# New key rows of a hybrid decoder step: 32x32 block transposes on the vector engine and stores in 128-byte runs, in place of a GpSimd join, TensorE transposes and a copy

### What is the reference?

```python
h = rmsnorm(x, pre_w)
proj = jnp.einsum('btd,de->bte', h, w_in)          # 1088 tokens, 1024 -> 4096 columns, float32
q_sb, k_sb, v_sb, g_sb, q_dl, k_dl, v_dl, g_dl = split(proj)
o_sb = stick_breaking_prompt(q_sb, k_sb, v_sb, sb_b)   # 8 heads of 64
o_dl = combine of dilated_prompt(q_dl, k_dl, v_dl, ...)  # 8 heads of 64
y = x + rmsnorm(mix_out(o_sb, g_sb, o_dl, g_dl, ...) @ w_out, post_w)
return y, k_sb, v_sb, k_dl, v_dl                    # and the same for the sample tokens
```

### What does the change do?

The `TK` units, `join_k`, their semaphores and the copy out of the bank are gone. Behind `k_lo`, VectorE transposes the K chunk straight from its projection bank into `stage`, in 32x32 blocks; only then is the bank freed. Block row x of a block (32 partitions) then holds 32 of the 128 columns for every token, so SyncE stores a chunk with four DMAs of 384 (or 256) runs of 128 bytes, and for the sample tokens with eight more. `stage_out` counts more DMAs, and a chunk's transpose waits for the store that last read its half of `stage`. As a phase now has an odd number of small units, `turn_bank` gets the parity of the phase.

```diff
-UNITS = _units([("K", 0), ("K", 1), ("TK", 0), ("K", 2), ("Q", 0), ("Q", 1), ...
+UNITS = _units([("K", 0), ("K", 1), ("K", 2), ("Q", 0), ("Q", 1), ...
-for _group, _behind, _k in ((("TK", 1), ("Q", 0), 1), (("TK", 2), ("Q", 0), 6), (("M", 0), ("K", 0), 6), (("M", 1), ("K", 2), 4)):
+for _group, _behind, _k in ((("M", 0), ("K", 0), 6), (("M", 1), ("K", 2), 4)):
...
+STORED = (64 + 192 + 16, 64 + 16 + 32)
...
-            return sc_bank[:, 2 + TURNS[name].index(item) % 2, :]
+            return sc_bank[:, 2 + (TURNS[name].index(item) + odd) % 2, :]
...
             def store_rows(ph, br, i, kind, j):
...
+                if kind == "K":
+                    sp.wait_ge(big_free, big_no(ph, ("K", j)) + 1)
+                    hold(sp, "sp")
+                    for x in range(4):
+                        cols = bass.ds(i * P + 32 * x, 32)
+                        own = stage[32 * x:32 * x + 32, j % 2].rearrange("p b c -> p (b c)")
+                        dst = rows_p[br][0][c0:c0 + n_p, cols].rearrange("(b p) c -> p b c", p=32)
+                        sp.dma_start(dst, own[:, 0:n_p].rearrange("p (b c) -> p b c", c=32)).then_inc(stage_out[j % 2], 16)
+                        for a in range(2 if j == 2 else 0):
+                            dst = rows_s[br][0][4 * a:4 * a + 4, :, cols]
+                            sp.dma_start(dst, own[:, n_p + 32 * a:n_p + 32 * a + 32]).then_inc(stage_out[j % 2], 16)
+                    return
...
                     if kind == "K":
-                        ins = ve.tensor_tensor(k_lo[br][:, c0:c0 + n_p], src[:, 0:n_p], k_hi[br][:, c0:c0 + n_p].bitcast(F32),
-                                               ALU.subtract)
+                        ve.tensor_tensor(k_lo[br][:, c0:c0 + n_p], src[:, 0:n_p], k_hi[br][:, c0:c0 + n_p].bitcast(F32), ALU.subtract)
                         if j == 2:
                             ve.tensor_copy(kept(1), tail)
-                            ins = ve.tensor_copy(turn[:, j % 2, n_p:n_all], tail)
+                        stored = {0: 0, 1: 0, 2: 64}[j]
+                        if not (isinstance(ph, int) and ph == 0 and stored == 0):
+                            dve.wait_ge(stage_out[j % 2], STORED[j % 2] * ph + stored)
+                        ins = ve.transpose(stage[:, j % 2].rearrange("p b c -> p (b c)")[:, 0:n_all], src[:, 0:n_all])
...
-                    elif kind == "TK":
...
-                        ins = ve.tensor_copy(stage[:, j % 2, 0:nb, :].rearrange("p b c -> p (b c)"), src[:, 0:n_p])
-                        if j == 2:
-                            ins = ve.tensor_copy(stage[0:NSAMP, j % 2, 2, :], src[0:NSAMP, 2 * P:3 * P])
...
-            def join_k(ph, br, j):
-                c0, n_p, _ = CHUNKS[j]
-                pool.wait_ge(big_free, big_no(ph, ("K", j)) + 1)
-                if not before(ph, 1):
-                    pool.wait_ge(gate_mul, 3 * ph)
-                gp.tensor_tensor(turn[:, j % 2, 0:n_p], k_hi[br][:, c0:c0 + n_p].bitcast(F32),
-                                 k_lo[br][:, c0:c0 + n_p].bitcast(F32), ALU.add).then_inc(turn_set, 1)
```

More of the change, by code:

```diff
@@ L56, in _units @@
     return [(g, k) for g in order for k in range(NK if g[0] in TILE else 1)]
-UNITS = _units([("K", 0), ("K", 1), ("TK", 0), ("K", 2), ("Q", 0), ("Q", 1), ("Q", 2), ("V", 0), ("V", 1), ("TV", 0),
+UNITS = _units([("K", 0), ("K", 1), ("K", 2), ("Q", 0), ("Q", 1), ("Q", 2), ("V", 0), ("V", 1), ("TV", 0),
                 ("V", 2), ("TV", 1), ("G", 0), ("TV", 2), ("G", 1), ("G", 2)])
-for _group, _behind, _k in ((("TK", 1), ("Q", 0), 1), (("TK", 2), ("Q", 0), 6), (("M", 0), ("K", 0), 6), (("M", 1), ("K", 2), 4)):
+for _group, _behind, _k in ((("M", 0), ("K", 0), 6), (("M", 1), ("K", 2), 4)):
     UNITS.insert(UNITS.index((_behind, _k)) + 1, (_group, 0))
@@ L198, in turn_order @@
 def turn_order(name):
-    out = [("T" + k, j) for k in "K" for j in range(3)] if name == "first" else []
+    out = []
     for s in range(NS):
@@ L341, in hymba_step @@
         small_done = sem("small_done")
-        tk_set = sem("tk_set")
         tv_set = sem("tv_set")
@@ L347, in hymba_step @@
         gate_mul = sem("gate_mul")
-        turn_set = sem("turn_set")
         stage_v = sem("stage_v")
@@ L429, in row_tile, with turn_bank @@
             return work[:, ROW_OFF[h, n]:ROW_OFF[h, n] + P * (n + 1)]
-        def turn_bank(name, item):
-            return sc_bank[:, 2 + TURNS[name].index(item) % 2, :]
+        def turn_bank(name, item, odd):
+            return sc_bank[:, 2 + (TURNS[name].index(item) + odd) % 2, :]
         def phase_of(kind, i):
@@ L485, in store_rows @@
             def store_rows(ph, br, i, kind, j):
[L487 to L493, removed]
                 c0, n_p, _ = CHUNKS[j]
                 nb = n_p // P
+                if kind == "K":
[10 more added lines that the diff above has]
+                    return
+                m = 3 + j
+                sp.wait_ge(stage_v, 3 * ph + j + 1)
+                hold(sp, "sp")
                 cols = bass.ds(i * P, P)
-                dst = rows_p[br][kv][c0:c0 + n_p, cols].rearrange("(b p) c -> p b c", p=P)
+                dst = rows_p[br][1][c0:c0 + n_p, cols].rearrange("(b p) c -> p b c", p=P)
                 sp.dma_start(dst, stage[:, m % 2, 0:nb, :]).then_inc(stage_out[m % 2], 16)
                 if j == 2:
-                    dst = rows_s[br][kv][:, :, cols]
+                    dst = rows_s[br][1][:, :, cols]
                     sp.dma_start(dst, stage[0:NSAMP, m % 2, 2, :]).then_inc(stage_out[m % 2], 16)
@@ L514, in projection_traffic @@
                                 if u[1] == (NK - 1 if u[0][0] in TILE else 0)]:
-                    if kind in ("TK", "TV"):
-                        store_rows(ph, br, i, kind, j)
-                    elif kind in TILE and j == 0:
+                    if kind in TILE and j == 0:
                         if TILE[kind] < 2:
@@ L523, in projection_traffic @@
                             load_tile(ph + 1, nxt[0], nxt[1], KINDS[TILE[kind] - 2])
+                    if kind in ("K", "TV"):
+                        store_rows(ph, br, i, kind, j)
             sp.dma_start(x_in[0], xp[0:P]).then_inc(x_loaded[0], 16)
@@ L625, in _ @@
             for b in range(2):
-                sp.wait_ge(stage_out[b], 64 * 8)
+                sp.wait_ge(stage_out[b], STORED[b] * 8)
             sp.wait_ge(big_done, NBIG * 7 + 9)
@@ L670, in _, with project @@
             mm = nc.tensor.matmul
-            def project(ph, units, name, before_name=None):
+            def project(ph, units, name, before_name=None, odd=0):
                 for unit in units:
@@ L678, in project @@
                     if kind not in TILE:
-                        small_group(2 * NPAIR if name == "last" else ph, kind, j, name, before_name)
+                        small_group(2 * NPAIR if name == "last" else ph, kind, j, name, before_name, odd)
                         continue
@@ L707, in bank_free @@
                     pe.wait_ge(low_set, NSTEPS * (ph - 1) + j + 1)
-                elif what == "TK":
-                    pe.wait_ge(tk_set, 3 * ph + j + 1)
                 elif what == "TV":
@@ L713, in bank_free, with small_group @@
                     pe.wait_ge(rooted, 4 * (ph - 1) + 2 * j + 1)
-            def small_group(ph, kind, j, name, before_name):
+            def small_group(ph, kind, j, name, before_name, odd=0):
                 if name is None:
@@ L723, in small_group @@
                     bank_free(ph, name, before_name, TURNS[name].index((kind, j)))
-                    out = turn_bank(name, (kind, j))
+                    out = turn_bank(name, (kind, j), odd)
                 if kind == "M":
@@ L728, in small_group @@
                     return
-                m = j + (3 if kind == "TV" else 0)
+                m = j + 3
                 n_p = CHUNKS[j][1]
[L731 to L735, removed]
+                pe.wait_ge(big_free, big_no(ph, ("V", j)) + 1)
                 for b in range(3):
@@ L783, in score, with turn_rows @@
                             last.then_inc(scored, 1)
-            def turn_rows(ph, k, name, before_name):
+            def turn_rows(ph, k, name, before_name, odd):
                 h, g, c = STEPS[k]
@@ L790, in turn_rows @@
                 bank_free(ph, name, before_name, TURNS[name].index(("T", k)))
-                bank = turn_bank(name, ("T", k))
+                bank = turn_bank(name, ("T", k), odd)
                 for x in range(step_columns(k) // P):
@@ L892, in attention @@
                     if first == 0 and s % 2 == 0:
-                        turn_rows(ph, s // 2, units, units_before)
+                        turn_rows(ph, s // 2, units, units_before, 1 - br)
                     for off, p in pieces_at(s):
@@ L896, in attention @@
                             score(*row_of(kind, i, off), p)
-                    project(ph, SHARE[units][s], units, units_before)
+                    project(ph, SHARE[units][s], units, units_before, 1 - br)
```

(25 more changed lines are left out.)

### Where does the old version spend its time?

How to read it: one execution, slowest core, us unless ns; L and a number is a source line. 1 busy time by engine, 2 the same in 40 slices (tenths; PEclk the granted TensorE clock), 3 DMA queues, 4 the chain that set the end, 5 groups by cost and what they waited for, 6 DMA issues and landing times.

```text
span 915.2 us, 16525 instructions
## 1 busy us (share of the span) xinstructions
PE 831.0 (91%) x5614; PEld 730.5 (80%) x5614; DVE 585.4 (64%) x1172; ACT 469.9 (51%) x913; POOL 329.2 (36%) x279
## 2 busy tenths in 40 slices
PE   3999989999988999997989999998988679999966
PEld 2888879999877998986879989888867557777744
DVE  5657876675787767676776775778668834353331
ACT  6526554543665554446554543666547643443330
POOL 2335544221465432335454221455401722332212
PEclk9999989999999999998999999999989789999997
DMA  8131212132212121331113132213026645676301
GB/s 273 41 109 39 62 33 82 37 93 75 67 33 86 33 63 33 108 100 34 52 54 88 31 94 79 62 30 89 9 84 205 205 142 185 198 215 214 127 24 46
DMA packets 112359, 83.11 MB, mean 91 GB/s; under 512 B 7890, under 2 KB 106450, under 8 KB 112018
## 3 DMA queue, kind: packets, MB, share of 16 engines
q1 hardware_dynamic: 110610, 69.46, 25.3%
q10 hardware_dynamic: 1664, 12.58, 4.1%
HBM read 64.98 MB, written 25.43 MB: 99 GB/s over the span
## 4 chain that ended last, share of the span: by engine, by line
PE 64%; issue 15%; POOL 7%; ACT 6%; DVE 6%; DMA 1%; POOLq 0%; SPq 0%; ACTq 0%; DVEq 0%
PE proj_bank L693 11%; PE proj_bank L695 10%; PE proj_bank L694 10%; PE sc_bank L921 10%; PE sc_bank L781 5%; PE sc_bank L796 5%; POOL work L1642 3%; PE o_bank L816 3%; PE o_bank L817 3%; POOL w_hi L1608 2%; PE proj_bank L823 2%; PE o_bank L878 2%; POOL w_lo L1610 1%; PE sc_bank L727 1%; DVE split L1388 1%
## 5 line engine op out<-in xcount | busy, mean ns | idle before, releaser
L693 PE MATMUL proj_bank<-h_hi,w_hi 128*128 128x384 f32 (+1 forms) x768 | 278.7, 363 | 0.0
L695 PE MATMUL proj_bank<-h_hi,w_lo 128*128 128x384 f32 (+1 forms) x768 | 254.6, 331 | 0.0
L694 PE MATMUL proj_bank<-h_lo,w_hi 128*128 128x384 f32 (+1 forms) x768 | 254.0, 331 | 0.0
L1388 DVE TENSOR_TENSOR split<-sc_bank,split 128x512 fp32r<-128x512 f32 (+1 forms) x160 | 101.5, 635 | 113.6 <-ACT split L1079 112.9
L693 PEld LDWEIGHTS proj_bank<-h_hi,w_hi 128*128 128x128 f32 x768 | 147.4, 192 | 19.2 <-issue 15.9
L1079 ACT ACTIVATE split<-sc_bank 128x512 fp32r<-128x512 f32 (+1 forms) x160 | 87.9, 550 | 125.3 <-PE sc_bank L796 122.7
L1642 POOL TENSOR_TENSOR work<-work 128x896 f32<-128x896 f32 (+7 forms) x64 | 92.7, 1451 | 164.5 <-DVE work L1434 164.5
L694 PEld LDWEIGHTS proj_bank<-h_lo,w_hi 128*128 128x128 f32 x768 | 147.7, 192 | 1.9 <-issue 1.9
L695 PEld LDWEIGHTS proj_bank<-h_hi,w_lo 128*128 128x128 f32 x768 | 146.7, 191 | 0.0
L796 PE MATMUL sc_bank<-consts,work 128*128 128x128 f32 x576 | 93.2, 281 | 20.3 <-ACT work L1100 13.6
L816 PE MATMUL o_bank<-split,v_st 128*128 128x256 f32 x320 | 87.9, 296 | 19.7 <-DVE split L1388 19.5
(11 more groups left out here) (141 smaller groups left out, 1377.0 us busy)
## 6 DMA issues: line engine op xcount, KB each, us to landing
w_raw<-in_w_in_dram SPq DMA_DIRECT2D x64, 256.0 KB, 2.9
out_dram<-stage SPq DMA_DIRECT2D x32, 192.0 KB
work<-in_x_prompt_dram SPq DMA_DIRECT2D x8, 512.0 KB, 8.7
tables<-in_c_prompt_table_dram ACTq DMA_DIRECT2D x8, 512.0 KB, 4.1
out_dram<-in_cache_k_dil_dram ACTq DMA_DIRECT2D x8, 512.0 KB, 4.3
out_dram<-in_cache_v_dil_dram ACTq DMA_DIRECT2D x8, 512.0 KB, 4.0
kc<-in_cache_k_sb_dram SPq DMA_DIRECT2D x64, 64.0 KB, 1.9
vc<-in_cache_v_sb_dram SPq DMA_DIRECT2D x64, 64.0 KB
```

What stands on the lines that cost most here:

```text
L693: mm(o, w_hi[s][:, k, :], h_hi[:, k, c0:c0 + n_all], start=(k == 0), stop=False)
L694: mm(o, w_hi[s][:, k, :], h_lo[:, k, c0:c0 + n_all], start=False, stop=False)
L695: last = mm(o, w_lo[s][:, k, :], h_hi[:, k, c0:c0 + n_all], start=False, stop=(k == NK - 1))
L1388: ve.tensor_tensor(a_lo[:, k % 2, 0:n], turn_bank(name, ("T", k))[:, 0:n], a_hi[:, k % 2, 0:n].bitcast(F32), ALU.subtract).then_inc(low_se ...
```

### How fast was the old version?

| | before |
|---|---|
| profiled execution's own span | 915.2 us |
| median of three timed runs | 915.52 us |
| PE busy | 831.0 us, 91% |
| DVE busy | 585.4 us, 64% |
| ACT busy | 469.9 us, 51% |
| POOL busy | 329.2 us, 36% |
| PE busy in 270 to 349 us, about one phase | 75.76 of 79 us |
| PE busy in 664 to 915 us | 211.53 of 251 us |
| chain that ended last | PE 64%, issue 15%, POOL 7%, ACT 6%, DVE 6% |

### What was expected?

TensorE, busy 91% of the span, was taken to set the time. Removing 24 transpose groups gives 9.4 us, less about 1 us for softmax waits, other terms nothing net or hidden: 907 us, range 901 to 912.5.

### Faster or slower?

Change in run time: -1.7%.

The changed kernel takes 900.68 us (four runs, 899.51 to 902.07) against 915.84 us (four runs, 915.5 to 916.18) on the same chip: a ratio of 0.9831, with a 95% interval of 0.9816 to 0.9846.

What follows compares the result with a forecast made beforehand.

Steps and rivals of the forecast that it cites:

- 24 groups of three transposes at 0.39 us: On TensorE, three groups in each of eight phases removed, 0.39 us from first load to first load: 9.4 us gained.
- 1 us for new waits on the softmax chain: On TensorE, slots of the remaining units shift a little and some gain may return as waits: about 1 us off.
- 24 us off the critical engine: GpSimd loses 24 joins of 1.0 us, about 24 us, letting subtractions and weight splits there start earlier.
- What leaves TensorE's queue comes off the end almost one for one: TensorE, 91% busy, sets the time; other engines' work counts only as far as it makes TensorE wait.
- VectorE's transpose: VectorE swaps 24 copies of 0.55 us for 24 transposes of the same sizes, about equal time: nothing net.
- The four times as many short stores: Stores go from 8,704 to 34,816 runs, near 7 us a phase over all queue engines, expected to be hidden.
- the way to a slower one: Slow short writes delay VectorE's third-chunk transpose and weight loads; 2 us lost per phase, about 922 us; slower: 0.07.
- The shifted slots of the remaining units: Projection units shift a little over the slots, perhaps returning some gain as softmax waits; about 1 us taken off.
- the queue's mean of 33 ns: Store queue: each of 26,000 more packets priced at about 33 ns, some 55 us of all engines together.

### Why the direction was right and the size wrong

The forecast was a gain of about 8.5 us: 24 groups of three transposes at 0.39 us taken from TensorE, less 1 us for new waits on the softmax chain (the steps from scores to probabilities, which TensorE then turns). The kernel went from 915.84 to 900.68 us, a gain of 15 us. The main cause is another one than the forecast's: **the joins on GpSimd had held up a chain that TensorE waits for, and their removal is worth two thirds of the gain by itself.** With only the joins taken out of the kernel before, and every key transpose left on TensorE, the time fell to 0.9885 of before; the whole change gives 0.9831. With the joins put back into the changed kernel as dead work, whose result nothing reads, it returned to 0.9998 of before, with no key transpose on TensorE.

**The step that failed: "24 us off the critical engine".** The forecast counted GpSimd's joins as work beside the engine that sets the time. It said that the subtractions and weight splits (into high and low parts) there would start earlier without them, but put no time to it, and its only term for the softmax chain was 1 us of new waits, which has the wrong sign. The timeline of GpSimd, busy 36% of the span, in a stick-breaking phase of the kernel before shows what that left out. Columns: start us, length us, engine, line, operation, and in brackets the idle time before it and what ended it:

```profile
280.71 0.74 POOL L1626 TENSOR_TENSOR turn<-k_hi,k_lo 128x256 f32<-128x256 f32 x1 [2.01 <-DVE turn L1285]
281.40 0.62 POOL L1608 CAST w_hi<-w_raw 128x512 fp32r<-128x512 f32 x1
282.10 1.29 POOL L1610 TENSOR_TENSOR w_lo<-w_raw,w_hi 128x512 fp32r<-128x512 f32 x1
283.33 1.81 POOL L1608 CAST w_hi<-w_raw 128x512 fp32r<-128x512 f32 x1
285.22 1.29 POOL L1610 TENSOR_TENSOR w_lo<-w_raw,w_hi 128x512 fp32r<-128x512 f32 x1
286.46 1.55 POOL L1642 TENSOR_TENSOR work<-work 128x640 f32<-128x640 f32 x1
```

The third join (L1626) stood 2.01 us until VectorE had emptied the bank of the third K chunk. The four weight splits came behind it, and behind them the subtraction of the running sum (L1642). The scan on VectorE that this subtraction needs ran from 282.56 us for 2.17 us, so it was ready at 284.73 us; the subtraction began at 286.46, 1.73 us late. ScalarE and TensorE then waited for it:

```profile
288.11 0.63 ACT L1093 ACTIVATE work<-work 128x512 f32<-128x512 f32 x1 [2.44 <-POOL work L1642]
...
289.77 0.72 ACT L1100 ACTIVATE work<-work 128x640 f32<-128x640 f32 x1
```

```profile
290.55 0.94 PE L796 MATMUL sc_bank<-consts,work 128*128 128x128 f32 x4 [3.24 <-ACT work L1100]
```

After the change the splits follow the previous subtraction at once, and the critical one waits for nothing but its scan. GpSimd and then TensorE in the same phase of the kernel after:

```profile
273.31 1.10 POOL L1605 CAST w_hi<-w_raw 128x512 fp32r<-128x512 f32 x1
274.49 1.62 POOL L1607 TENSOR_TENSOR w_lo<-w_raw,w_hi 128x512 fp32r<-128x512 f32 x1
276.06 0.60 POOL L1605 CAST w_hi<-w_raw 128x512 fp32r<-128x512 f32 x1
276.74 1.29 POOL L1607 TENSOR_TENSOR w_lo<-w_raw,w_hi 128x512 fp32r<-128x512 f32 x1
279.46 1.57 POOL L1631 TENSOR_TENSOR work<-work 128x640 f32<-128x640 f32 x1 [1.43 <-DVE work L1431]
```

```profile
283.19 0.66 PE L799 MATMUL sc_bank<-consts,work 128*128 128x128 f32 x4 [1.18 <-ACT work L1103]
```

TensorE's wait fell from 3.24 to 1.18 us. The Trainium skill, "PSUM — Partial Sum Buffer", section "Engine vs sequencer instructions", says that GpSimd's queue is strictly first in, first out; the trace agrees, with a subtraction that was ready at 284.73 us and began at 286.46. That the place in the order matters more than the amount of work was shown by keeping the dead joins but moving the third one behind the subtraction: 0.988 of before instead of 0.9998. What TensorE still waited longer there (2.44 us instead of 1.18) can be followed in the trace to the second join, which held up an earlier subtraction by 2.0 us. How the late start works is only in part settled: the cast at 283.33 us took 1.81 us beside the scan, where the like cast at 276.06 us after the change took 0.60 us. That is 1.2 of the 1.73 us. The join pushed the splits under the scan, so the wait in the queue and the slowing of what runs side by side came together, and no run takes them apart.

**The clock was missing from the sum.** Right after the 3.24 us in which TensorE stood idle, its granted clock fell to half, 1.2 of 2.4 GHz, for 3.4 us; after the 1.18 us it did not. The columns are the stretch, its length, busy us of PE, PEld, DVE, ACT and POOL, granted clock, DMA share and GB/s. Before:

```profile
287.30:290.55 3.25, 0.01 (x2) 0.00 (x1) 2.62 (x2) 2.35 (x4) 1.82 (x2) 1.00 0.74 216
290.80:294.20 3.40, 3.40 (x16) 3.28 (x14) 1.82 (x2) 2.46 (x4) 0.33 (x2) 0.50 0.32 94
```

And after:

```profile
283.20:286.60 3.40, 3.40 (x24) 3.08 (x25) 2.14 (x4) 1.95 (x3) 1.75 (x2) 1.00 0.09 14
```

So it went in all three stick-breaking phases of these rows: waits of 3.15 to 3.24 us before, each with a half-clock stretch at its end or right behind it, and of 1.18 to 1.19 us after, with none. The length of the wait does not decide it alone: with the third join moved, waits of 2.41 and 2.44 us were followed by one and a wait of 2.60 us was not.

With that, one stick-breaking phase is accounted for. It went from 84.71 to 80.14 us, and TensorE's idle time in it from 3.24 to 1.18 us: 2.06 us. Its busy time went from 81.47 to 78.96 us. The kernel without joins but with all transposes has 79.95 us at full clock, so 1.52 us of this is the clock and 0.99 us the three groups of transposes. Over the three such phases, 14.7 us shorter, the same sums give 6.1 us of waiting, 5.7 us of clock and 2.9 us of transposes. The forecast had only the last term.

**"What leaves TensorE's queue comes off the end almost one for one" held only once GpSimd was out of the way.** With the joins put back into the changed kernel, TensorE's shorter queue gave nothing: TensorE waited 4.64 us instead of 3.24, 0.47 us of it because it came earlier and 0.93 us because it was released later. With the joins gone, 24 more groups (the value rows turned twice) took the kernel from 0.9831 to 0.9879 of before, about 4.4 us, where the forecast had 9.4 us for as many groups. (The medians, 900.68 and 907.1 us, differ by 6 us, but the kernel before ran 2 us slower beside the second.) So the joins alone are worth 0.0115 and the groups alone 0.0048, together 0.0163 of the 0.0169 that the change gained.

A group is 0.33 us and not 0.39: the forecast took the distance between weight loads, while the first matmuls of such a group and of what follows start at 278.97 and 279.29 us. The dilated phases show no gain, 258.14 us for three before and 258.08 after, but not at the same clock: in the first the granted clock was 1.00 before and 0.98 after. At full clock a dilated phase took 83.86 us before. The two runs of the changed kernel with the joins back as dead work each have such a phase at full clock without key transposes, of 83.26 us with the joins at their place and of 83.29 us with the third one moved, which is this row:

```profile
175.67:258.96 83.29, 79.75 (x526) 71.99 (x525) 60.03 (x130) 44.71 (x87) 31.27 (x25) 1.00 0.23 65
```

So the groups are worth about 0.6 us there, and in the first dilated phase the clock took it back. Why the clock fell there was not tried, and nothing here would have let one forecast it: that part of the result is luck.

**What held.** VectorE's transpose cost about what the copy had that it replaced (0.57 against 0.55 us), and VectorE's copies were nearly off the path: the kernel without joins, with those copies, and the changed kernel with the value rows turned twice, without them, have as many transposes on TensorE and took 907.08 and 907.1 us. The four times as many short stores stayed hidden: the weight loads landed in 2.8 us against 2.9, and no store stands among VectorE's waits in the changed kernel, though the forecast had named such waits as the way to a slower one. The shifted slots of the remaining units made no difference that the total shows (901.84 us, 0.9833 of before, with the slots of before).

### What carries over to other kernels?

An engine that is busy a third of the time can still be on the critical path: what counts is who stands behind whom in its queue. Before work of a lightly used engine is called free, look in its timeline at what it waits for in order, and follow what comes next in that queue to the engine that sets the time. And where a removed instruction had both work on the busy engine and a wait on a quiet one, undo the two one at a time: here the end of the wait alone was worth two thirds of the gain, and with the wait put back nothing was left of it.

### What did the runs show of the hardware?

VectorE's scan over 128x640 took 2.16 us where GpSimd's subtraction ran beside it and 1.48 us where GpSimd was idle. The timelines of VectorE, before:

```profile
287.20 2.16 DVE L1434 TENSOR_TENSOR_SCAN work<-work 128x640 f32<-128x640 f32 x1
```

and after:

```profile
281.78 1.48 DVE L1431 TENSOR_TENSOR_SCAN work<-work 128x640 f32<-128x640 f32 x1
```

GpSimd's cast of 0.60 us (276.06 us after) took 1.81 us when it began during a scan (283.33 us before). The Trainium skill, "SBUF — State Buffer", section "Who interferes with whom", says that the two engines share a pair of ports under an exclusive lock; these longer times fit that, but no run here shows which instruction held the ports. All such scans together took 99.0 us before and 91.7 us after, 100.7 us with the joins put back and 95.4 us with the third of them moved, so a part of the joins' price may lie here.

The 27,808 additional packets of the store queue raised its time from 25.3% of 915.2 us to 27.0% of 900.3 us of 16 engines, 11.5 us together or 6.6 ns a packet; the forecast had taken the queue's mean of 33 ns.
